# Condition sums of the opening moved from TensorE to VectorE, and the order of four weight loads

### What does this kernel compute?

```python
cs = jax.nn.silu(c)
for i in range(DEPTH):
    mod = (cs @ ada_w[i] + ada_b[i])[:, None, :]
    sh1, sc1, g1, sh2, sc2, g2 = jnp.split(mod, 6, axis=-1)
    hm = x * (1.0 + sc1) + sh1
    ...
        y = multiscale_pool_mixer(hm, pool_w_in[j], pool_w_grp[j], pool_scale[j], pool_w_out[j])
    ...
    x = layer_norm(ALPHA * x + (1.0 + g1) * y, ln1_g[i], ln1_b[i])
    hf = x * (1.0 + sc2) + sh2
    y = moe_ffn(hf, ...)
    x = layer_norm(ALPHA * x + (1.0 + g2) * y, ln2_g[i], ln2_b[i])
```

### What was edited?

VectorE accumulates scale and shift of quarters 1, 2 and 3; TensorE computes only those of quarter 0. One semaphore counts the six accumulated halves. The pool's output weights are issued ahead of condition slices 6 and 7, slice 7 waits for the end of the input projection, and VectorE finishes both gate halves (slices 4 and 5) before it begins slice 6.

```diff
             load_ada(4)
-            sp.wait_ge(scale_mm, 4)
+            sp.wait_ge(quarter_acc, 5)
             load_ada(5)
-            sp.wait_ge(shift_acc, 2)
-            load_ada(6)
-            load_ada(7)
             for i in range(2):
                 sp.dma_start(units(2 * i, 2), a["pool_w_out"][i]).then_inc(wout_in[i], 16)
+            sp.wait_ge(quarter_acc, 6)
+            load_ada(6)
             sp.wait_ge(u_mm, 4)
+            load_ada(7)
             load_ada(8)
             sp.wait_ge(ada_acc, 1)
             load_ada(9)
...
-            pool.wait_ge(scale_mm, 4)
+            pool.wait_ge(quarter_acc, 5)
             load_gate(0, 0)
...
+            for i in range(2):
+                act.wait_ge(quarter_mm, i + 1)
+                copy(quarter_sums(i, 0), PS[:, 6 - i, i * QCOL:(i + 1) * QCOL]).then_inc(quarter_copied, 1)
             for q in range(QUARTERS):
-                act.wait_ge(scale_mm, q + 1)
-                if q >= 2:
-                    act.wait_ge(sum_mm, q - 1)
-                copy(quarter_sums(0, q), PS[:, 6, 0:QCOL]).then_inc(quarter_copied, 1)
-                if q < 2:
-                    act.wait_ge(shift_mm, q + 1)
-                    copy(quarter_sums(1, q), PS[:, shift_bank(q), QCOL:2 * QCOL]).then_inc(quarter_copied, 1)
                 act.wait_ge(sum_read, q + 1)
                 act.wait_ge(hT_mm, q + 1)
...
             for q in range(QUARTERS):
-                if q >= 2:
-                    dve.wait_ge(quarter_in[1][q], 16)
-                    dve.wait_ge(sum_mm, q - 1)
+                for i in range(2) if q else ():
+                    dve.wait_ge(quarter_in[i][q], 16)
+                    if q >= 2:
+                        dve.wait_ge(sum_mm, q - 1)
                     for k in range(KD):
-                        w = quarter_w(1, q)[:, k, :]
+                        w = quarter_w(i, q)[:, k, :]
                         if k == 0:
-                            last = V.tensor_scalar(quarter_sums(1, q), w, csil[:, 0:1], None, ALU.mult)
+                            last = V.tensor_scalar(quarter_sums(i, q), w, csil[:, 0:1], None, ALU.mult)
                         else:
-                            last = V.scalar_tensor_tensor(quarter_sums(1, q), w, csil[:, k:k + 1], quarter_sums(1, q), ALU.mult, ALU.add)
+                            last = V.scalar_tensor_tensor(quarter_sums(i, q), w, csil[:, k:k + 1], quarter_sums(i, q), ALU.mult, ALU.add)
                         if k == KD - 1:
-                            last.then_inc(shift_acc, 1)
+                            last.then_inc(quarter_acc, 1)
...
-            for n in (4, 5, 6):
+            for n in (4, 5):
                 gemv(n)
-            ada_final(4)
-            ada_final(5)
-            gemv(7)
-            gemv(8)
+            for n in (4, 5):
+                ada_final(n)
+            for n in (6, 7, 8):
+                gemv(n)
...
             def quarter_sum(q):
 
-                pe.wait_ge(quarter_copied, 2 * q + 2 if q < 2 else q + 3)
-                if q >= 2:
-                    pe.wait_ge(shift_acc, q - 1)
                 if q:
+                    pe.wait_ge(quarter_acc, 2 * q)
                     pe.wait_ge(sum_read, q)
+                else:
+                    pe.wait_ge(quarter_copied, 2)
...
                     if q < QUARTERS - 1:
-                        if n == 1:
-                            quarter_ada(0, q + 1)
                         if n == 3:
                             transpose_quarter(q + 1)
-                            if q == 0:
-                                quarter_ada(1, q + 1)
                         if n == 5:
                             quarter_sum(q + 1)
```

More of the change, by code:

```diff
@@ L297, in quarter_w @@
             return units((0, 1, 4, 5)[q] + 2 * i, 1).rearrange("p (k n) -> p k n", k=KD)
-        def shift_bank(q):
-            return 6 if q else 5
         def quarter_sums(i, q):
@@ L358, in build @@
         quarter_in = [[sem(f"{name}_in{q}") for q in range(QUARTERS)] for name in ("scale_w", "shift_w")]
-        scale_mm, shift_mm, quarter_copied, shift_acc = sem("scale_mm"), sem("shift_mm"), sem("quarter_copied"), sem("shift_acc")
+        quarter_mm, quarter_copied, quarter_acc = sem("quarter_mm"), sem("quarter_copied"), sem("quarter_accumulated")
         hq_act, hq_dve = sem("hq_act"), sem("hq_dve")
@@ L1537, in transpose_quarter, with first_quarter_ada @@
                 last.then_inc(hT_mm, 1)
[L1539 to L1543, removed]
+            def first_quarter_ada(i):
+                pe.wait_ge(quarter_in[i][0], 16)
                 for k in range(KD):
                     cg = 32 * (k % 4)
-                    last = mm(PS[cg:cg + 32, shift_bank(q) if i else 6, i * QCOL:(i + 1) * QCOL], crep[:, k, :], quarter_w(i, q)[:, k, :],
+                    last = mm(PS[cg:cg + 32, 6 - i, i * QCOL:(i + 1) * QCOL], crep[:, k, :], quarter_w(i, 0)[:, k, :],
                               start=k < 4, stop=k >= 4, tile_position=(0, cg))
-                last.then_inc((scale_mm, shift_mm)[i], 1)
+                last.then_inc(quarter_mm, 1)
             def quarter_sum(q):
-                pe.wait_ge(quarter_copied, 2 * q + 2 if q < 2 else q + 3)
-                if q >= 2:
-                    pe.wait_ge(shift_acc, q - 1)
                 if q:
+                    pe.wait_ge(quarter_acc, 2 * q)
                     pe.wait_ge(sum_read, q)
+                else:
+                    pe.wait_ge(quarter_copied, 2)
                 for i in range(2):
-                    one = cst[:, C_SEL:C_SEL + 1] if i == 0 or q < 2 else cst[:, C_ONE:C_ONE + 1]
+                    one = cst[:, C_ONE:C_ONE + 1] if q else cst[:, C_SEL:C_SEL + 1]
                     for k in range(2):
@@ L1574, in _ @@
             pe.wait_ge(ident_ready, 2)
-            quarter_ada(0, 0)
-            quarter_ada(1, 0)
+            first_quarter_ada(0)
+            first_quarter_ada(1)
             quarter_sum(0)
```

### What did one profiled run look like?

How to read it: one execution, slowest core, us unless ns; L and a number is a source line. 1 busy time by engine, 2 the same in 40 slices (tenths; PEclk the granted TensorE clock), 3 DMA queues, 4 the chain that set the end, 5 groups by cost and what they waited for, 6 DMA issues and landing times.

```text
span 1457.6 us, 18098 instructions
## 1 busy us (share of the span) xinstructions
PE 1410.0 (97%) x6986; PEld 772.8 (53%) x6988; DVE 654.1 (45%) x1233; ACT 394.7 (27%) x630; POOL 50.2 (3%) x39
## 2 busy tenths in 40 slices
PE   8999999999999999999999999899999999999995
PEld 3655444444444444477888887454444444444442
DVE  1686222222222312388878678653333423333325
ACT  1323211212121211353645545422121212111111
POOL 0000200000000000031000000102000000000000
PEclk9999999999999999999999999899999999999998
DMA  9997999999999999978346450659999999999991
GB/s 388 427 413 290 399 425 427 428 427 428 428 427 429 428 427 427 424 280 326 140 183 269 179 211 22 266 217 421 422 429 427 429 428 429 429 427 427 427 427 79
DMA packets 42599, 522.39 MB, mean 358 GB/s; under 512 B 4752, under 2 KB 4880, under 8 KB 7472
## 3 DMA queue, kind: packets, MB, share of 16 engines
q1 hardware_dynamic: 40880, 515.79, 84.7%
q0 software_dynamic: 1664, 5.83, 1.1%
HBM read 520.55 MB, written 1.05 MB: 358 GB/s over the span
## 4 chain that ended last, share of the span: by engine, by line
PE 92%; DVE 5%; ACT 1%; issue 1%; DMA 1%; SPq 0%; DVEq 0%; ACTq 0%
PE psum L1736 30%; PE psum L1786 16%; PE psum L1722 9%; PE psum L1713 8%; PE psum L1861 6%; PE psum L1862 3%; PE psum L1864 3%; PE psum L1650 2%; PE psum L1584 2%; PE psum L1621 2%; PE psum L1865 1%; DVE modulation_sums L1014 1%; PE psum L1772 1%; PE psum L1908 1%; PE psum L1931 1%
## 5 line engine op out<-in xcount | busy, mean ns | idle before, releaser
L1736 PE MATMUL psum<-weights,slots_of_tokens 128*64 128x512 f32 x2048 | 450.9, 592 | 0.3
L1736 PEld LDWEIGHTS psum<-weights,slots_of_tokens 128*64 128x64 f32 x2048 | 154.4, 137 | 284.8 <-issue 284.8
L1786 PE MATMUL psum<-weights,hidden_T 128*64 128x512 f32 x1024 | 233.8, 598 | 7.6 <-DVE slots_T L1332 7.6
L1326 DVE TENSOR_TENSOR hidden<-gate,psum 128x256 f32<-128x256 f32 x64 | 26.9, 421 | 327.1 <-ACT gate L874 327.1
L1786 PEld LDWEIGHTS psum<-weights,hidden_T 128*64 128x64 f32 x1024 | 71.5, 136 | 134.7 <-issue 134.7
L1713 PE MATMUL psum<-slot_matrix,h_parts 128*128 128x512 f32 x512 | 141.6, 403 | 0.0
L1722 PE MATMUL psum<-slot_rows,slots_T 128*128 128x512 f32 x512 | 136.8, 410 | 3.8 <-DVE slot_rows L1347 2.2
L1861 PE MATMUL psum<-h_transposed_parts,slice_parts 128*128 128x512 f32 x384 | 137.3, 401 | 1.9 <-DVE h_transposed_parts L1397 1.9
L1722 PEld LDWEIGHTS psum<-slot_rows,slots_T 128*128 128x128 f32 x512 | 92.1, 190 | 73.0 <-issue 50.3
L874 ACT ACTIVATE gate<-psum 128x256 f32<-128x256 f32 x64 | 24.6, 385 | 376.3 <-PE psum L1736 376.3
L1862 PE MATMUL psum<-h_transposed_parts,slice_parts 128*128 128x256 f32 x384 | 107.6, 280 | 0.0
(11 more groups left out here) (209 smaller groups left out, 1442.6 us busy)
## 6 DMA issues: line engine op xcount, KB each, us to landing
weights<-in_exp_w_gu SPq DMA_DIRECT2D x128, 2048.0 KB, 12.2
weights<-in_exp_w_down SPq DMA_DIRECT2D x62, 2048.0 KB, 10.4
weights<-in_attn_w_in SPq DMA_DIRECT2D x27, 1024.0 KB, 7.6
slots_of_tokens<-in_ada_w SPq DMA_DIRECT2D x11, 2048.0 KB, 8.8
weights<-in_ada_w SPq DMA_DIRECT2D x8, 2048.0 KB, 14.3
slice_raw<-in_attn_w_in SPq DMA_DIRECT2D x9, 1024.0 KB, 6.4
weights<-in_ada_w SPq DMA_DIRECT2D x8, 1024.0 KB, 17.5
weights<-in_pool_w_in SPq DMA_DIRECT2D x4, 1024.0 KB, 21.3
```

Of the source, the lines that this page charges most:

```text
L1736: last = mm(PS[j * SLOTS:(j + 1) * SLOTS, BGU, :], XgT[ob][:, k, s0:s0 + SLOTS], gu_w(ws + j, k), start=k == 0, stop=k == KD - 1, tile_pos ...
L1786: last = mm(PS[j * SLOTS:(j + 1) * SLOTS, BD + half, :], HT[:, k, j * SLOTS:(j + 1) * SLOTS], dn_w(ws + j)[:, k, half * HALF:(half + 1) * ...
```

### What were the times without the change?

| what | before |
|---|---|
| device time, median of 3 runs | 1458.55 us (1457.98 to 1460.75) |
| device time of the profiled execution | 1459.65 us |
| span of the profiled execution | 1457.6 us |
| TensorE matmul busy | 1410.0 us, 97% of the span |
| TensorE weight load busy | 772.8 us, 53% |
| VectorE busy | 654.1 us, 45% |
| ScalarE busy | 394.7 us, 27% |
| mean granted TensorE clock | 0.989 |
| DMA, mean over the span | 358 GB/s |

### What happened to the run time?

The edit hardly moved the run time (+0.39%).

The changed kernel takes 1465.39 us, the median of 6 runs; the kernel before takes 1459.61 us in 6 runs. The ratio is 1.0039, 95% interval 1.0029 to 1.0050: between 4.2 and 7.3 us slower. One of the six runs of the changed kernel took 1817.2 us at a mean granted clock of 0.747; the ratio leaves it out, the median counts it, and the other five have a median of 1465.08 us.

A forecast was written before the change was run, and what follows sets the result against it. The prediction took TensorE to bound the opening before the change and VectorE after it. A 2.65 us wait at the first norm less 0.2 us won in the opening made 2.45 us more, 1461.0 us, range 1457.8 to 1464.5.

The forecast's parts named there:

- the opening wins nothing: Opening, quarters 1 to 3: VectorE becomes the limit at 10.2 us a quarter against 9.4 on TensorE; quarter 3 starts 0.2 us earlier.
- the wait at the norm: First norm: condition slices 6 to 8 end at 90.0 us, the norm at 96.5, and TensorE waits 2.65 us before its transposes.
- The risk that was named: Opening: idle stretches lower TensorE's clock to half speed; one such stretch loses 2.8 us and gives 1463.8 us.

### Why was the prediction right and wrong?

**The main cause.** The change is slower because its new order of work makes VectorE late at the first norm. TensorE idles 2.56 us for the norm's output, and behind the idle time its clock is at half, so that the 16 products behind the norm's transposes take 8.57 us in place of 6.87. The stretch from the end of the opening (the first scale and shift with the pool's input projection) to the first expert products grows from 78.86 to 83.20 us, by 4.34 us, and nothing in it is given back. The new order alone, with the old opening, has the same 83.20 us and measures 1.0038 (1.0023 to 1.0053) of the time before; the changed opening alone, with the old order, has 78.66 us and measures 1.0003 (0.9992 to 1.0014).

**Right: the opening wins nothing.** It was forecast that four groups of products of about 1 us each taken off TensorE bring only 0.2 us, because each quarter of the scale and shift then takes two accumulations and a bias addition on VectorE and a sum on TensorE, 10.2 us, where TensorE had needed 9.4. Measured: 10.08 us a quarter, bias additions at 26.57, 36.65 and 46.73 us (forecast 26.7, 36.9, 47.0), the opening 0.48 us shorter in the profiled execution. That is no measured gain: the old opening itself ended at 55.86 us in one trace and at 54.23 in another. TensorE's busy time fell and turned into idle time.

**Right: the wait at the norm.** Slices 6 to 8 of the condition, which VectorE accumulates ahead of the norm, were forecast to end at 90.0 us and TensorE to wait 2.65 us for the norm. (The forecast's own times, the norm's end at 96.5 and the transposes' old start at 93.96, make 2.54.) The residual behind the slices began at 89.28, and TensorE idled 2.56 us. In the traces each half of the order makes the wait. With the old loads and the new order on VectorE slice 6 still stands behind the second gate (72.92 us), the idle time is again 2.56 us, and the kernel takes 1464.87 us; with the new loads and the old order on VectorE the slice lands only at 69.38 us, behind the output weights, and the idle time is 2.00 us, though that kernel's 1460.91 us is only 1.5 us above before.

**Wrong: the sum left out the clock behind that wait.** The prediction added 2.65 us for the wait, took off 0.2, and said 1461.0 us, with 1464.5 at most; it thought of the clock only as a risk, and only in the opening. The missing term is 1.69 us: with 12 products of constants put into the wait, which take 2.61 us and are read by nothing, the granted clock stayed at 1.00, the 16 products took 6.87 us, the stretch took 81.51 us, and the kernel 1462.36 us. In all five traces with an idle wait there, of 2.00 to 2.56 us, the half clock followed: the transposes and the 16 products together take 9.66 to 9.73 us, where they take 7.99 with the wait filled. The Trainium skill's page "TensorE: Matmul & The Clock Gate", section "HAM oscillation — how this bites in real kernels", describes this chain for long waits on loads, a wait between groups of products that makes the next group start throttled. The trace agrees, 8.57 us for 6.87, behind a wait of 2.56 us for VectorE and ScalarE.

The missing term alone doesn't reach the measured time. With it the sum is 2.65 + 1.69 - 0.2 = 4.14 us, which makes 1462.7 us from the 1458.55 it started at. The measured 1465.39 is 2.7 us more: 1.06 us because the kernel before took 1459.61 us in the six runs beside it, and 1.6 us that no trace ties to the change.

That a wait can be followed by half clock could have been read before the change. The trace of the kernel before has a wait of TensorE for VectorE and ScalarE of the same kind, in the second layer (timeline, TensorE), and as many products of the same shape at full clock soon after:

```profile
938.10 6.59 PE L1650 MATMUL psum<-weights,h_transposed 128*128 128x512 f32 x8 [3.61 <-ACT h_transposed L757]
...
945.41 3.60 PE L1650 MATMUL psum<-weights,h_transposed 128*128 128x512 f32 x8
```

Behind 3.61 us of idle time eight products take 6.59 us and not 3.60. The row shows what such products can lose, 3 us, and not what the program loses. In the other seven traces the same eight products behind the same 3.61 us take 5.40 us (four traces), 6.56 (one) and 3.70 (two). In all eight the next products that need VectorE, those of the router, start 10.8 to 10.9 us after the eight did, so that at this place the half clock of the eight cost next to nothing.

**The risk that was named, half borne out.** The prediction's way to clearly slower, half clock behind the idle stretches of the opening, shows in four of the six traces with the changed opening. In three of them it makes the opening about 1.5 to 1.7 us longer than at full clock (the prediction had 2.8 for one such stretch); in the fourth it falls into time that TensorE would have waited anyway. The half clock there is no more than a smaller part of the measured outcome: the changed opening alone is between 1.2 us faster and 2.0 us slower than before.

**What stays open.** The stretch is 4.34 us longer; the medians are 5.8 and, in a second job, 6.7 us above before (intervals 4.2 to 7.3 and 4.5 to 8.9 us), so that a further microsecond or two isn't excluded. The opening can't settle it: the six traces with the changed opening end it between 54.96 and 57.10 us, the two with the old one at 54.23 and 55.86. Nor can the time behind the first expert products, where the program is unchanged: it was 1322.9 us in the trace before and 1320.6 and 1325.3 us in two traces of the changed kernel. Of the 4.7 us between these two, 2.97 lie in the second layer, where one of them ran the router's products and part of the 16 behind them at half clock after an idle stretch of 2.82 us. Whether the change makes such stretches more frequent isn't shown.

### What carries over to other kernels?

When work is moved off the bounding engine, add up a whole cycle of the engine that takes it, hand-overs included; here 10.1 us against 9.4 ate all of a 4 us saving. An order that brings a load forward puts another back: follow what was put back to the engine that waits for it, and from there to the next point at which the bounding engine needs its result. Price an idle wait of TensorE by its length and by what slow products behind it can lose, from a row in which TensorE had waited; look at more than one execution, and at whether anything waits for those products.

### What did the runs show of the hardware?

An idle stretch of 2.00 us was enough to drop TensorE's clock to half, in a stream of products that had run at full clock before it; I had expected that only of the opening, with its long run of gaps. Shorter stretches went either way: of eleven idle stretches of 1.4 to 1.6 us in the openings of the six traces, six were followed by half clock and five weren't (20 products behind 1.61 us of idle time took 8.69 us in one execution of the changed kernel and 10.39 us behind 1.60 us in another). A longer stretch doesn't settle it either: behind 3.61 us of idle time in the second layer eight products ran at full clock in two of eight traces (3.70 us). The Trainium skill's page "TensorE: Matmul & The Clock Gate", section "Part 1: The HAM clock gate", says that the clock has two levels, 1.2 and 2.4 GHz, and that the number of slow products differs between runs of one kernel because the monitor isn't in step with the kernel's start. The two executions differ as it says, but no run here shows the reason.

Half clock doesn't always cost: in one execution with the changed opening alone, the 12 products behind the sums of quarter 1 took 7.09 us in place of 5.40, and the last quarter's sums still came at 45.69 us, where they came at 45.64 without it, since TensorE would have waited for VectorE in that time.
